# Six places for normalised keys, a ring of twenty weight slots, and a new order of the attention's stages

## The edit

Normalised keys get six places for four, the ring has 20 slots for 21, the KEY room four for three, so that there are as many slots in all. The three plans are reordered: the first values come ahead of most of the queries, key sums come earlier, scores start earlier, the last keys stand behind the values, and one output item stands between the scores. No operation is added or taken away.

```diff
--- before.py
+++ after.py
@@ -48,12 +48,12 @@
 
 
 PE_PLAN = [
-    ("first",), ("q", 0, 0), ("q", 0, 1), ("q", 0, 2), ("stats",), ("v", 0, 0), ("q", 0, 3), ("sums", 0), ("v", 0, 1),
-    ("v", 0, 2), ("sums", 1), ("q", 1, 0), ("v", 0, 3), ("sums", 2), ("k", 3), ("q", 1, 1), ("q", 1, 2), ("sums", 3),
-    ("turn", 0), ("k", 4), ("v", 1, 0), ("k", 5), ("sums", 4), ("scores", 0), ("q", 1, 3), ("v", 1, 1), ("sums", 5),
-    ("tails", 0), ("scores", 1), ("v", 1, 2), ("scores", 2), ("k", 6), ("tails", 1), ("turn", 1), ("v", 1, 3), ("sums", 6),
-    ("scores", 3), ("mix", 0), ("k", 7), ("tails", 2), ("mix", 1), ("scores", 4), ("tails", 3), ("mix", 2), ("sums", 7),
-    ("scores", 5), ("tails", 4), ("mix", 3), ("scores", 6), ("tails", 5), ("mix", 4), ("scores", 7), ("wo", 0, 0),
+    ("first",), ("q", 0, 0), ("stats",), ("v", 0, 0), ("sums", 0), ("q", 0, 1), ("q", 0, 2), ("v", 0, 1), ("sums", 1),
+    ("v", 0, 2), ("sums", 2), ("q", 0, 3), ("q", 1, 0), ("v", 0, 3), ("k", 3), ("q", 1, 1), ("turn", 0), ("q", 1, 2),
+    ("k", 4), ("sums", 3), ("scores", 0), ("v", 1, 0), ("q", 1, 3), ("sums", 4), ("k", 5), ("tails", 0), ("v", 1, 1),
+    ("scores", 1), ("v", 1, 2), ("sums", 5), ("turn", 1), ("v", 1, 3), ("tails", 1), ("k", 6), ("scores", 2), ("mix", 0),
+    ("k", 7), ("mix", 1), ("sums", 6), ("scores", 3), ("tails", 2), ("sums", 7), ("scores", 4), ("tails", 3), ("mix", 2),
+    ("wo", 0, 0), ("scores", 5), ("tails", 4), ("mix", 3), ("scores", 6), ("tails", 5), ("mix", 4), ("scores", 7),
     ("tails", 6), ("mix", 5), ("wo", 0, 1), ("tails", 7), ("mix", 6), ("wo", 0, 2), ("mix", 7), ("wo", 0, 3), ("wo", 1, 0),
     ("wo", 1, 1), ("wo", 1, 2), ("wo", 1, 3),
 ]
@@ -62,33 +62,33 @@
 ACT_PLAN = [
     ("const",), ("th", 0), ("th", 1), ("sq", 0), ("fhi", 0, 0), ("fhi", 0, 1), ("th", 2), ("th", 3), ("fhi", 1, 0),
     ("fhi", 1, 1), ("sq", 1), ("th", 4), ("th", 5), ("fhi", 2, 0), ("fhi", 2, 1), ("th", 6), ("th", 7), ("sq", 2),
-    ("sq", 3), ("sq", 4), ("xoh",), ("hi", "q", 0, 0), ("sq", 5), ("hi", "q", 0, 1), ("sq", 6), ("hi", "q", 0, 2), ("qsq",),
-    ("sq", 7), ("hi", "v", 0, 0), ("hi", "v", 1, 0), ("hi", "v", 0, 1), ("hi", "v", 1, 1), ("hi", "q", 0, 3), ("ksq", 0),
-    ("rv",), ("hi", "q", 1, 0), ("vout", 0, 0), ("hi", "k", 3), ("ksq", 1), ("qsqr", 0), ("rk", 0), ("rq", 0),
-    ("vout", 0, 1), ("vout", 0, 2), ("ksq", 2), ("hi", "q", 1, 1), ("rk", 1), ("hi", "q", 1, 2), ("hi", "k", 4),
-    ("hi", "v", 2, 0), ("hi", "v", 3, 0), ("rk", 2), ("vout", 0, 3), ("ksq", 3), ("hi", "v", 2, 1), ("hi", "v", 3, 1),
-    ("hi", "k", 5), ("qs", 0), ("rk", 3), ("ksq", 4), ("hi", "q", 1, 3), ("vout", 1, 0), ("hi", "k", 6), ("ksq", 5),
-    ("log", 0), ("qsqr", 1), ("hi", "k", 7), ("rk", 4), ("rq", 1), ("vout", 1, 1), ("prob", 0), ("rk", 5), ("log", 1),
-    ("vout", 1, 2), ("log", 2), ("ksq", 6), ("prob", 1), ("qs", 1), ("hi", "wo", 0, 0), ("vout", 1, 3), ("hi", "wo", 0, 1),
-    ("log", 3), ("rk", 6), ("mixh", 0), ("hi", "wo", 0, 2), ("hi", "wo", 0, 3), ("hi", "wo", 1, 0), ("ksq", 7), ("prob", 2),
-    ("mixh", 1), ("hi", "wo", 1, 1), ("log", 4), ("prob", 3), ("mixh", 2), ("log", 5), ("rk", 7), ("prob", 4), ("mixh", 3),
-    ("log", 6), ("prob", 5), ("mixh", 4), ("log", 7), ("hi", "wo", 1, 2), ("prob", 6), ("mixh", 5), ("hi", "wo", 1, 3),
+    ("sq", 3), ("sq", 4), ("xoh",), ("hi", "q", 0, 0), ("sq", 5), ("sq", 6), ("hi", "v", 0, 0), ("hi", "v", 1, 0),
+    ("sq", 7), ("qsq",), ("hi", "v", 0, 1), ("hi", "v", 1, 1), ("ksq", 0), ("hi", "q", 0, 1), ("hi", "q", 0, 2), ("rv",),
+    ("vout", 0, 0), ("ksq", 1), ("hi", "q", 0, 3), ("rk", 0), ("hi", "q", 1, 0), ("vout", 0, 1), ("ksq", 2), ("rk", 1),
+    ("vout", 0, 2), ("rk", 2), ("hi", "k", 3), ("qsqr", 0), ("hi", "q", 1, 1), ("rq", 0), ("hi", "q", 1, 2), ("hi", "k", 4),
+    ("hi", "v", 2, 0), ("hi", "v", 3, 0), ("vout", 0, 3), ("ksq", 3), ("hi", "v", 2, 1), ("qs", 0), ("hi", "v", 3, 1),
+    ("hi", "q", 1, 3), ("hi", "k", 5), ("ksq", 4), ("log", 0), ("rk", 3), ("vout", 1, 0), ("qsqr", 1), ("hi", "k", 6),
+    ("rk", 4), ("rq", 1), ("ksq", 5), ("prob", 0), ("hi", "k", 7), ("vout", 1, 1), ("log", 1), ("vout", 1, 2), ("qs", 1),
+    ("rk", 5), ("hi", "wo", 0, 0), ("prob", 1), ("vout", 1, 3), ("hi", "wo", 0, 1), ("hi", "wo", 0, 2), ("hi", "wo", 0, 3),
+    ("ksq", 6), ("log", 2), ("mixh", 0), ("hi", "wo", 1, 0), ("hi", "wo", 1, 1), ("mixh", 1), ("ksq", 7), ("log", 3),
+    ("prob", 2), ("rk", 6), ("log", 4), ("prob", 3), ("rk", 7), ("mixh", 2), ("hi", "wo", 1, 2), ("log", 5), ("prob", 4),
+    ("mixh", 3), ("log", 6), ("prob", 5), ("mixh", 4), ("log", 7), ("prob", 6), ("mixh", 5), ("hi", "wo", 1, 3),
     ("prob", 7), ("mixh", 6), ("mixh", 7),
 ]
 
 DVE_PLAN = [
     ("tl", 0), ("tl", 1), ("flo", 0, 0), ("flo", 0, 1), ("tl", 2), ("tl", 3), ("flo", 1, 0), ("flo", 1, 1), ("add", 1),
     ("tl", 4), ("tl", 5), ("flo", 2, 0), ("flo", 2, 1), ("tl", 6), ("tl", 7), ("xos",), ("add", 2), ("xol",), ("add", 3),
-    ("lo", "q", 0, 0), ("lo", "q", 0, 1), ("add", 4), ("lo", "q", 0, 2), ("add", 5), ("add", 6), ("add", 7),
-    ("lo", "v", 0, 0), ("lo", "v", 1, 0), ("lo", "v", 0, 1), ("lo", "v", 1, 1), ("lo", "q", 0, 3), ("e2",), ("ksql", 0),
-    ("lo", "q", 1, 0), ("e2own",), ("small",), ("ms", 0), ("lo", "k", 3), ("ksql", 1), ("qred", 0), ("kn", 0), ("qn", 0),
-    ("ms", 1), ("ksql", 2), ("lo", "q", 1, 1), ("kn", 1), ("ms", 2), ("lo", "q", 1, 2), ("lo", "k", 4), ("lo", "v", 2, 0),
-    ("lo", "v", 3, 0), ("kn", 2), ("ksql", 3), ("lo", "v", 2, 1), ("lo", "v", 3, 1), ("lo", "k", 5), ("ms", 3), ("kn", 3),
-    ("ksql", 4), ("lo", "q", 1, 3), ("ms", 4), ("lo", "k", 6), ("ksql", 5), ("soft", 0), ("qred", 1), ("lo", "k", 7),
-    ("qn", 1), ("kn", 4), ("ms", 5), ("kn", 5), ("soft", 1), ("soft", 2), ("ksql", 6), ("lo", "wo", 0, 0), ("ms", 6),
-    ("lo", "wo", 0, 1), ("kn", 6), ("mixl", 0), ("lo", "wo", 0, 2), ("lo", "wo", 0, 3), ("soft", 3), ("ksql", 7),
-    ("mixl", 1), ("lo", "wo", 1, 0), ("soft", 4), ("ms", 7), ("mixl", 2), ("soft", 5), ("kn", 7), ("mixl", 3),
-    ("lo", "wo", 1, 1), ("soft", 6), ("mixl", 4), ("soft", 7), ("mixl", 5), ("lo", "wo", 1, 2), ("lo", "wo", 1, 3),
+    ("lo", "q", 0, 0), ("add", 4), ("add", 5), ("add", 6), ("lo", "v", 0, 0), ("add", 7), ("lo", "v", 1, 0),
+    ("lo", "v", 0, 1), ("lo", "v", 1, 1), ("e2",), ("ksql", 0), ("lo", "q", 0, 1), ("lo", "q", 0, 2), ("e2own",),
+    ("small",), ("ms", 0), ("ksql", 1), ("lo", "q", 0, 3), ("kn", 0), ("lo", "q", 1, 0), ("ms", 1), ("ksql", 2), ("kn", 1),
+    ("ms", 2), ("kn", 2), ("lo", "k", 3), ("qred", 0), ("lo", "q", 1, 1), ("qn", 0), ("lo", "q", 1, 2), ("lo", "k", 4),
+    ("lo", "v", 2, 0), ("lo", "v", 3, 0), ("ksql", 3), ("lo", "v", 2, 1), ("lo", "v", 3, 1), ("lo", "q", 1, 3), ("ms", 3),
+    ("lo", "k", 5), ("ksql", 4), ("soft", 0), ("kn", 3), ("ms", 4), ("qred", 1), ("lo", "k", 6), ("kn", 4), ("qn", 1),
+    ("ksql", 5), ("lo", "k", 7), ("soft", 1), ("ms", 5), ("kn", 5), ("lo", "wo", 0, 0), ("lo", "wo", 0, 1),
+    ("lo", "wo", 0, 2), ("lo", "wo", 0, 3), ("ksql", 6), ("soft", 2), ("mixl", 0), ("lo", "wo", 1, 0), ("lo", "wo", 1, 1),
+    ("mixl", 1), ("ksql", 7), ("ms", 6), ("soft", 3), ("kn", 6), ("ms", 7), ("soft", 4), ("kn", 7), ("mixl", 2),
+    ("lo", "wo", 1, 2), ("soft", 5), ("mixl", 3), ("soft", 6), ("mixl", 4), ("soft", 7), ("mixl", 5), ("lo", "wo", 1, 3),
     ("mixl", 6), ("mixl", 7),
 ]
 
@@ -138,13 +138,13 @@
 
 SPLIT = PLACE["pool", 0]
 
-A_SLOTS, K_SLOTS, Z_SLOTS = 3, 4, 2
-
-RAW_SLOTS, HI_SLOTS = 21, 6
+A_SLOTS, K_SLOTS, Z_SLOTS = 3, 6, 2
+
+RAW_SLOTS, HI_SLOTS = 20, 6
 
 ROOMS = {
     "TOKEN": (8, max(USED["k", PAIRS - 1], USED["v", 3, 1])),
-    "KEY": (3, DONE_BEFORE["scores", PAIRS - 1]),
+    "KEY": (4, DONE_BEFORE["scores", PAIRS - 1]),
     "VALUE0": (2, DONE_BEFORE["mix", PAIRS // 2 - 1]),
     "VALUE1": (2, DONE_BEFORE["mix", PAIRS - 1]),
     "HIGH": (HI_SLOTS, USED[ITEMS[SPLIT - 1]]),
```

## The computation

```python
for i in range(2):                       # SEQ 512, D_MODEL 1024, 16 heads of 64, D_FF 2816
    h = rmsnorm(x, mix_norm[i])
    if i == 0: x = x + stick_breaking_attention(h, w_qkv, q_gain, k_gain, w_o)
    else:      x = x + multiscale_pool_mixer(h, pool_w, pool_scale)
    x = x + swiglu_ffn(rmsnorm(x, ffn_norm[i]), ffn_w_gu[i], ffn_w_down[i])

# in the attention, q and k RMS-normalised per head, mask = key_pos < q_pos:
z = q @ k.T * HEAD_DIM ** -0.5
log_1m = where(mask, log_sigmoid(-z), 0)
tail = cumsum(log_1m, reverse=True) - log_1m
a = where(mask, exp(log_sigmoid(z) + tail), 0)
o = a @ v                                # then o @ w_o
```

## Baseline

| what | value |
|---|---|
| median of 3 runs (range) | 338.41 us (337.15 to 340.14) |
| profiled execution, its span on the slowest core | 335.4 us, 333.7 us |
| spans of the 8 cores | 328.0 to 333.7 us |
| granted clock of the cores | 0.979 (the slowest, core 3) to 0.999 |
| TensorE busy | 317.9 us (95%) |
| VectorE, ScalarE busy | 188.1 us (56%), 181.6 us (54%) |
| DMA | 91.03 MB, 273 GB/s over the span |
| TensorE's waits of the last stage (L1323) | 1.2 us, 2 times |
| one stage on TensorE at full clock, starts in the timeline | keys 5.6, scores 0.94, tails 0.95, mix 0.94, sums 0.47, one output item 1.4 us |

### Profiler output for the unedited kernel

How to read it: one execution, slowest core, us unless ns; L and a number is a source line. 1 busy time by engine, 2 the same in 40 slices (tenths; PEclk the granted TensorE clock), 3 DMA queues, 4 the chain that set the end, 5 groups by cost and what they waited for, 6 DMA issues and landing times.

```text
span 333.7 us, 4296 instructions; the slowest of 8 cores (328.0 to 333.7 us)
## 1 busy us (share of the span) xinstructions
PE 317.9 (95%) x1563; PEld 213.5 (64%) x1563; DVE 188.1 (56%) x281; ACT 181.6 (54%) x292; POOL 4.0 (1%) x18
## 2 busy tenths in 40 slices
PE   7699999999999998998989999999999899999993
PEld 5587787878888888986646666666666633334320
DVE  0799653672474369855779999898983401001000
ACT  2899354673562498555599787878890222111000
POOL 4000000000000000000000000000000000000000
PEclk9799999999999999679999999999999999999999
DMA  7999999481200168989999999999999999999981
GB/s 153 310 318 361 333 344 308 152 320 67 89 36 2 63 229 252 326 268 279 372 324 302 365 312 341 336 349 325 314 329 341 341 339 314 330 346 327 346 309 36
DMA packets 25748, 91.03 MB, mean 273 GB/s; under 512 B 3192, under 2 KB 3552, under 8 KB 25728
## 3 DMA queue, kind: packets, MB, share of 16 engines
q1 hardware_dynamic: 25728, 90.76, 82.2%
HBM read 90.48 MB, written 0.26 MB: 272 GB/s over the span
## 4 chain that ended last, share of the span: by engine, by line
PE 90%; DVE 3%; ACT 3%; DMA 2%; issue 1%; DVEq 0%; SPq 0%; ACTq 0%
PE PS L1008 20%; PE PS L1010 20%; PE PS L1009 20%; PE PS L1288 11%; PE PS L1323 6%; PE PS L1117 3%; PE PS L1146 2%; DMA XT<-in_x_t 2%; PE PS L1130 1%; PE PS L1132 1%; PE PS L1308 1%; DVE RAW_LOW L756 1%; PE PS L1264 1%; ACT HIGH_LOW L513 1%; PE PS L1234 1%
## 5 line engine op out<-in xcount | busy, mean ns | idle before, releaser
L756 DVE TENSOR_TENSOR RAW_LOW<-RAW,HIGH_LOW 128x1024 fp32r<-128x1024 f32 x66 | 78.2, 1221 | 10.0 <-ACT HIGH_LOW L513 9.9
L513 ACT ACTIVATE HIGH_LOW<-RAW 128x1024 fp32r<-128x1024 f32 x66 | 66.5, 1051 | 13.2 <-PE PS L1010 12.0
L1008 PE MATMUL PS<-HIGH_LOW,HT 128*80 128x512 f32 x104 | 41.6, 400 | 1.2 <-DVE RAW_LOW L756 1.1
L1010 PE MATMUL PS<-HIGH_LOW,HT 128*80 128x512 f32 x104 | 41.0, 395 | 0.0
L1008 PE MATMUL PS<-HH,HIGH_LOW 128*128 128x512 f32 x64 | 25.9, 404 | 3.6 <-DVE RAW_LOW L765 3.6
L1009 PE MATMUL PS<-RAW_LOW,HT 128*80 128x512 f32 x74 | 29.1, 394 | 0.0
L1010 PE MATMUL PS<-HH,RAW_LOW 128*128 128x512 f32 x64 | 25.7, 402 | 0.0
L1009 PE MATMUL PS<-HL,HIGH_LOW 128*128 128x512 f32 x64 | 25.5, 399 | 0.0
L1008 PE MATMUL PS<-HIGH_LOW,HH 128*128 128x512 f32 x64 | 25.2, 394 | 0.0
L1010 PE MATMUL PS<-HIGH_LOW,HL 128*128 128x512 f32 x64 | 25.0, 390 | 0.0
L1009 PE MATMUL PS<-RAW_LOW,HH 128*128 128x512 f32 x64 | 24.9, 390 | 0.0
(11 more groups left out here) (193 smaller groups left out, 547.1 us busy)
## 6 DMA issues: line engine op xcount, KB each, us to landing
RAW<-in_weights SPq DMA_DIRECT2D x108, 512.0 KB, 14.5
TOKEN<-in_weights SPq DMA_DIRECT2D x31, 512.0 KB, 14.3
VALUE<-in_weights SPq DMA_DIRECT2D x12, 512.0 KB, 13.2
KEY<-in_weights SPq DMA_DIRECT2D x9, 512.0 KB, 12.3
HIGH<-in_weights SPq DMA_DIRECT2D x6, 512.0 KB, 19.1
XT<-in_x_t SPq DMA_DIRECT2D x4, 512.0 KB, 10.0
XOT<-in_x_q_t SPq DMA_DIRECT2D x1, 320.0 KB, 12.2
QN<-in_x_q SPq DMA_DIRECT2D x1, 320.0 KB, 15.4
```

The lines of the kernel that those rows point to most:

```text
L513: nc.scalar.activation(high(name), raw(name), ACT.Copy).then_inc(w_hi, 1)
L756: nc.vector.tensor_tensor(low(name), raw(name), high(name).bitcast(F32), ALU.subtract).then_inc(w_lo, 1)
L1008: nc.tensor.matmul(out_, lh, rh, start=start, stop=False)
L1010: return nc.tensor.matmul(out_, ll, rh, start=False, stop=stop)
```

## Expected

DMA loads and TensorE were taken to end together, with everything after the attention set by the loads' restart. Terms -1.4 + 1.6 + 1.9 = +2.1 us, part likely saved, taken as +1: 339.5 us, range 334.5 to 344.5.

## Measured

The kernel now needs 1.2% more time.

| what | before | after |
|---|---|---|
| median | 338.41 us | 344.29 us |
| ratio on the same chip | | 1.012 (95% interval 1.0065 to 1.0175) |
| spans of the 8 cores, profiled execution | 328.0 to 333.7 us | 331.4 to 341.4 us |
| last-stage waits of TensorE (L1323), by core | 1.2 to 4.1 us | 1.4 to 6.2 us |
| DMA engines' busy share from 120 to 160 us, by core | 0.91 to 0.95 | 0.87 to 0.91 on three cores, 0.72 to 0.81 on five |

The changed kernel is 1.2% slower, about 4 us.

A forecast was written before the change was run, and what follows sets the result against it.

The forecast's parts named there:

- the forecast +1 us: Whole kernel: the load stream's sum of +2.1 us, part of it likely saved, taken as +1 us.
- within 1%: Whole kernel's time against before: chance 0.58 of staying within 1%; faster by over 1% 0.18, slower by over 1% 0.24.
- Everything behind the attention starts from how early the loads restart: After the attention: DMA engines are busy nearly throughout from 143 us, so the loads' restart sets when all later work starts.
- TOKEN is released 1.4 us earlier: Last keys: one scores (0.94 us) and one key sums (0.47) leave from ahead, so TOKEN loads start about 1.4 us earlier.
- 19.8 us behind the keys, 1.9 more than now: Last keys to last scores: two 8.7 us turns from 1.4 us behind, plus scores; 1.9 us more hole in loads.
- nine loads behind the last keys' release: Between TOKEN and KEY loads: nine 512 KB loads, 1.6 us each, fill only some 15 of 17.9 us.
- Part of it is likely saved, as the loop runs at full clock at times: Attention's loop of scores to probabilities: full clock at times likely saves part of +2.1 us, so +1 is taken.
- the sum of +2.1: Load stream: -1.4 us earlier release, +1.6 one more load, +1.9 later last scores, together +2.1 us.
- One load more, 1.6 us: Weight ring: with 20 slots it no longer holds one load at TOKEN's release, costing 1.6 us.
- The strongest way to the other side: Last keys to last scores: without stall and clock fall 14.4 us, loads restart 1 to 2 us earlier, about 335 us.

## Afterwards

### Why the prediction was right, and what it had wrong

The prediction was 339.5 us with a range to 344.5, and 344.29 was measured: slower, as forecast. That it lies inside the range, by 0.2 us, owes to luck, as the largest part of the loss came from falls of the clock, of which the prediction expected a saving. By the ratio the step is about 4 us, four times the forecast +1 us. The ratio's interval, 1.0065 to 1.0175, does not settle whether it is within 1%, which had the greatest chance, or over it.

**The main cause** is the fall of TensorE's clock. The new order puts the key sums of the seventh pair, five scores in place of four and an output item behind the last keys, and TensorE, which waited 2.3 us between 120 and 160 us, waits 4.9 us on a core at full clock. On five of eight cores its granted clock then fell to 0.50 for several microseconds (before on one). On these five the last scores, which release the loads into the old keys' memory, came 19.9 to 22.5 us behind the last keys' release, the DMA engines' busy share from 120 to 160 us was 0.72 to 0.81, and the cores ended at 337.6 to 341.4 us; the three others had 18.0 us, 0.87 to 0.91 and 331.4 to 333.9 us. With constant matmuls in these waits and nothing else changed, the kernel went from 1.012 to 1.0031 of before, all cores at full clock in that stretch and the last scores no earlier (17.7 to 18.3 us). The second cause is the ring of 20: the new plans with the old sizes took 1.0073, the remaining 0.5% being one load's 1.6 us; the new sizes with the old plans lengthened cores without a fall (mean clock above 0.985, all executions on one chip) from 331.9 to 333.6 us in the mean. The longer way from the last keys to the last scores costs little by itself: with the plans alone such cores took 332.1 us, and with plans, filling and the old sizes the ratio was 0.9999, at about 0.91 of the clock. How much of a fall's cost comes through late loads and how much through TensorE's own lateness stays open: with the plans alone the cores whose clock fell waited only 0 to 1.8 us for loads at the end.

**"Everything behind the attention starts from how early the loads restart": held at full clock.** With only the loads into the keys' memory held back, the kernel took 1.0114 of before, 2.9 us more on cores without a fall, though TensorE began the second FFN as early. With 3.9 us of work put in TensorE's way alone, such cores took 331.0 us, as before on that chip (332.3 for 331.3 with the cores of lower clock). But at about 0.91 of the clock the same work cost all of its 4 us (1.0119), so TensorE's path is close behind the loads.

**"TOKEN is released 1.4 us earlier": about 1.1 us.** These are the loads into the tokens' memory, which wait for the last keys. In the two executions that are compared here their first issue hardly moved, from 124.6 to 124.5 us in the mean over the cores. But executions differ: over three profiled ones of each order the means are 124.9 and 123.8 us. The prediction made no allowance for that scatter, which is as large as the gain.

**"19.8 us behind the keys, 1.9 more than now": the mis-sized term.** The 19.8 was near the truth: 19.7 us in the mean over the cores, 18.0 at full clock. The 17.9 it was set against (17.4 between the two issues themselves) was wrong as a base. It was read from core 3 with the fall of its clock in it (the prediction itself priced 6.2 us of waits and half clock there); seven cores of the same execution took 14.2. The step is +3.8 us at full clock and +5.1 from core 3 to the new slowest core. But it is not a hole of that size in the loads: with the plans alone, on cores at full clock, the loads into the old keys' memory went out 2.5 us later (at 141.1 us for 138.7), and the new order sends one more load ahead of them (54 for 53), which fills 1.6 us of it. By these two numbers an estimate for the order alone is +0.9 us; measured without falls were 0.2 to 0.8. The prediction's own terms for the order, -1.4 and +1.9, come to +0.5 beside that, which is two errors that cancel. It also counted nine loads behind the last keys' release, where the row shows eight.

**"Part of it is likely saved, as the loop runs at full clock at times": failed, the wrong way round.** Without falls of the clock the changed kernel with its waits filled takes 2.4 us more than the one before, close to the sum of +2.1; it is the falls that make it about 4 us at the slowest core, where the prediction took 1.1 us off. The loop was at half clock more often, not less. In the profiled executions it fell on 9 of 16 cores with the new order and its waits, on 5 of 24 with the old order, on none of 8 with the waits filled; over all executions a mean clock of 0.985 or less stood on 64 of 118, 56 of 300 and 2 of 80 cores. The Trainium skill says in "TensorE: Matmul & The Clock Gate", section "What's actually happening", that the throttled clock is the default and activity releases it; with the waits filled all cores stayed at 1.00 from 120 to 160 us, which agrees with it.

**"One load more, 1.6 us": right in size,** 1.012 against 1.0073 by the ratios, whose intervals overlap, and 1.7 us by cores without a fall with the sizes changed alone.

**The strongest way to the other side** was a loop without waits. Six places for keys can't give that: with four places and the same plans TensorE waited the same 4.9 us.

### What to carry to other kernels

Read a base from a core on which nothing happened, and compare the others with it: the page shows the slowest core, which is often the one whose clock fell, and a stretch read there already holds the loss that the change is feared to bring. When stages are moved ahead of a release of memory, look at what is left behind it to fill TensorE's waits. Here the added waits cost little by themselves and much by the clock that fell in them. Where waits can't be removed, matmuls on constants of about their length can keep the clock; here 39 of them gave back about 3 us. And compare more than one execution of each kernel: the earlier release was absent in one pair and 1.1 us over three of each, and the slot of the ring cost 3 us by core in one pair and 1.7 us over all.

### What the runs showed of the hardware

Short waits between busy stages were enough to halve the granted clock, but not surely. Before, on core 3, the clock fell right behind waits of 0.8 and 0.3 us (scores of 1.93 us at 135.18, for 1.10 until then) and was back at 1.00 from 146 us on; seven cores with the same two waits stayed at 1.00. With the new order, core 7 fell right behind the wait of 1.3 us (0.50 from 130 to 136 us), and again behind waits of 0.4 and 0.8 us (0.50 from 144 to 152 us). No wait in the stretch was longer than 1.3 us, and it fell on about half of the cores. The Trainium skill's page "TensorE: Matmul & The Clock Gate", section "HAM oscillation — how this bites in real kernels", tells of waits for data that throttle the engine again and again; the same was seen here with waits for other engines, and they were shorter than the page's 3 to 5 us.
